# PEER layer step: 96 gathered and 192 dense tokens in place of 80 and 208

## The edit

The split between the two ways of treating a token moves: 192 dense tokens and 96 gathered ones, three full batches of 32. The table matmuls go from 416 and 208 columns to 384 and 192. The spreads are set closer (one in 4.29 units in place of 4.67); each token's value sum has a place of its own, where two followed each other before, and the last eight go in at every second unit. The gathered tokens' kept sums are multiplied by their gate in place, after each batch; the residual is loaded again when few value sums are left, and added later. The final sums of squares are taken partly between the last units, the last of them for one channel block alone. Further edits follow from the sizes: six blocks of 16 tokens in place of five in the preparation, and the sample tokens' key scores of the first two pairs put later.

```diff
-ND = 208
+ND = 192
 NGT = T - ND
 TBLKS = ND // TB
...
-NR = 64
-NT = NGT - NR
-ROWS = 2 * NR
+NT = 16
 BATCH_ENDS = (TS - 1, 2 * TS - 1, NGT - 1)
...
 def spread_unit(t):
-    return 14 * t // 3 - 20
+    return 408 * t // 95 - 20
...
 def token_unit(t):
-    return spread_unit((t | 1) + 9)
+    if t >= NGT - 8:
+        return spread_unit(NGT - 1) + 8 + 2 * (t - NGT + 8)
+    return min(spread_unit(t + 9), spread_unit(NGT - 1) + 7)
...
-            for i in range(5):
+            for i in range(6):
                 if i == 4:
                     pool.wait_ge(hs_turned, 1)
...
                         if t + 2 < NGT:
                             pool.wait_ge(token_used, t + 1)
                             gather(vg[t % 2], v_rows, t + 2, vg_in[t % 2])
-
-            pool.wait_ge(token_used, NGT)
-            pool.dma_start(x2[:, :, :].rearrange("p k t -> p (k t)"), spill_d).then_inc(x1_in, 16)
+                        if t == NGT - 6:
+                            pool.wait_ge(dots_done, NGT)
+                            pool.dma_start(x2[:, :, :].rearrange("p k t -> p (k t)"), spill_d).then_inc(x1_in, 16)
...
-            for k in range(4):
+            for k in range(5):
+                c0, c1 = (0, 4, 8, 12, 15)[k], (4, 8, 12, 15, 16)[k]
                 act.wait_ge(x2_ready, k + 1)
-                act.activation(sq[:, 4 * k:4 * k + 4, :], x2[:, 4 * k:4 * k + 4, :], ACT.Square).then_inc(sq_ready, 1)
+                act.activation(sq[:, c0:c1, :], x2[:, c0:c1, :], ACT.Square).then_inc(sq_ready, 1)
...
                 v_blocks(q + c // 4, c, 1, zb[:, c % 4, :], 0, GI).then_inc(unit_used, 1)
-
-            for k in range(2):
-                pe.wait_ge(sq_added, KC // 2 + k)
-                pe.matmul(vb[:, 0, 0:T], ones, sq[:, 4 * k, :], start=(k == 0), stop=False)
-            for k in range(8, KC):
-                if k % 4 == 0:
-                    pe.wait_ge(sq_ready, KC // 2 + 2 + k // 4)
-                last = pe.matmul(vb[:, 0, 0:T], ones, sq[:, k, :], start=False, stop=(k == KC - 1))
+                if c >= 13:
+                    k = c - 13
+                    pe.wait_ge(sq_added, KC // 2 + k)
+                    pe.matmul(vb[:, 0, 0:T], ones, sq[:, 4 * k, :], start=(k == 0), stop=False)
+
+            for k in range(12, 15):
+                if k == 12:
+                    pe.wait_ge(sq_ready, KC // 2 + 5)
+                pe.matmul(vb[:, 0, 0:T], ones, sq[:, k, :], start=False, stop=False)
+            pe.wait_ge(sq_ready, KC // 2 + 6)
+            last = pe.matmul(vb[:, 0, 0:T], ones, sq[:, 15, :], start=False, stop=True)
             last.then_inc(stat_ready, 1)
...
+            def gate_kept(i):
+
+                dve.wait_ge(ys_kept, i + 1)
+                y = y_kept[i][:, :, :].rearrange("p k (j t) -> p k j t", j=4)
+                gate = m_g5[:, :, 0:1].rearrange("p (j k) b -> p k j b", k=4)
+                mark(dve.tensor_tensor(y, y, gate.to_broadcast([P, 4, 4, TS]), ALU.mult))
+
+            def residual_kept():
+
+                dve.wait_ge(x1_in, 16)
+                for i in range(2):
+                    x = x2[:, :, ND + TS * i:ND + TS * i + TS].rearrange("p (j k) t -> p k j t", k=4)
+                    mark(dve.tensor_tensor(x, x, y_kept[i][:, :, :].rearrange("p k (j t) -> p k j t", j=4), ALU.add))
...
-                if n == token_unit(NGT - 1) + 14:
-                    residual_gathered()
+                for i in range(2):
+                    if n == token_unit(BATCH_ENDS[i]) + 6:
+                        gate_kept(i)
+                if n == token_unit(NGT - 1) + 4:
+                    residual_samples()
...
                 if n >= LAST_QUADS + 8:
                     settle()
+                    if n == LAST_QUADS + 8:
+                        residual_kept()
```

More of the change, by code:

```diff
@@ L306, in layer_kernel @@
     vg = [at(f"vg{b}", [P, D], F32, peer + 76160 + 8192 * b) for b in range(2)]
-    h_rows = [at(f"h_rows{b}", [P, 2, 512], F32R, (x_at + 14336, peer + 67968)[b]) for b in range(2)]
-    h_tail = at("h_tail", [P, 512], F32R, peer + 72064)
+    h_rows = [at(f"h_rows{b}", [P, 2, 512], F32R, (x_at + 14336, peer + 67968, peer + 72064)[b]) for b in range(3)]
     twice = [at(f"twice{i}", [P, KC, 2, NT], F32, zone + 45568 + 2048 * i if i < 4 else peer + 74112) for i in range(5)]
+    twice += twice[0:1]
     pick_tail = at("pick_tail", [P, 4, NT], F32R, peer + 97024)
     lo_rows = at("lo_rows", [P, 1], F32, peer + 97280)
-    ys = at("ys", [P, 512], F32, peer + 74112)
+    ys = at("ys", [P, 512], F32, peer + 49536)
     y_kept = [at(f"y_kept{b}", [P, 4, P], F32, peer + 92544 + 2048 * b) for b in range(2)]
     x2 = at("x2", [P, KC, T], F32, peer + 51584)
-    y_new = at("y_new", [P, KC, NGT], F32, peer + 76160)
+    y_new = at("y_new", [P, KC, TS], F32, peer + 76160)
     one1 = [at(f"one1_{b}", [P, 8, NK], F32, peer + 4096 * b) for b in range(2)]
     one2 = [at(f"one2_{b}", [P, 8, NK], F32, peer + 8192 + 4096 * b) for b in range(2)]
-    stage = [at(f"stage{b}", [P, NK, TB], F32, peer + (51712, 16640)[b]) for b in range(2)]
+    stage = [at(f"stage{b}", [P, NK, TB], F32, peer + (16640, 51712)[b]) for b in range(2)]
     G_first = at("G_first", [P, 2, TBLKS, GI * TB], F32, peer + 76160)
@@ L1141, in _ @@
                     act.wait_ge(hs_turned, 2)
-                    act.activation(h_tail[:, :], vb[:, 2, :], ACT.Copy).then_inc(hs_copied, 1)
+                    act.activation(h_rows[2][:, :, :], vb[:, 2:4, :], ACT.Copy).then_inc(hs_copied, 1)
                 if j < KC // 2 - 1:
@@ L1626, in q_pair, with sample_key_scores @@
                 project(pe, Q_WQ + j, j % 2, Z_WQ + 2 * j)
+            def sample_key_scores(j):
+                for hp in range(2 * j, 2 * j + 2):
+                    last = pe.matmul(vb[TS * (hp // 4):TS * (hp // 4) + TS, 3, NK * (hp % 4):NK * (hp % 4) + NK],
+                                     qpT[:, hp, SEQ:T], keysT[:, hp, :], start=True, stop=True)
+                return last
             def key_scores(j):
@@ L1635, in key_scores @@
                         at_hp = NK * (2 * tt + hp % 2)
[L1636 to L1639, removed]
+                        last = pe.matmul(vb[:, j % 2, at_hp:at_hp + NK], qpT[:, hp, P * tt:P * tt + P],
+                                         keysT[:, hp, :], start=True, stop=True)
+                if j >= 2:
+                    last = sample_key_scores(j)
                 last.then_inc(s_ready, 1)
@@ L1670, in _ @@
             pe.wait_ge(hs_split, 2)
-            turn_tokens(4, 2).then_inc(hs_turned, 1)
+            turn_tokens(4, 2)
+            turn_tokens(5, 3).then_inc(hs_turned, 1)
             key_scores(0)
@@ L1675, in _ @@
                 q_pair(j)
+                if j == 3:
+                    pe.wait_ge(hs_split, 3)
+                    sample_key_scores(0)
+                    sample_key_scores(1)
                 key_scores(j - 1)
@@ L1796, in spread_token @@
                 i, tt = t // NT, t % NT
-                rows = h_rows[i // 2][:, i % 2, :] if i < 4 else h_tail[:, :]
+                rows = h_rows[i // 2][:, i % 2, :]
                 for j in range(4):
@@ L2306, in _ @@
             for j in range(KC // 2):
+                if j == 3:
+                    dve.wait_ge(hs_copied, 3)
+                    dve.scalar_tensor_tensor(h_rows[2][:, :, :], vb[:, 2:4, :], lo_rows[:, 0:1],
+                                             h_rows[2][:, :, :].bitcast(F32), ALU.mult, ALU.subtract) \
+                        .then_inc(hs_split, 1)
                 if j >= 3:
@@ L2322, in _ @@
                                                  ALU.mult, ALU.subtract).then_inc(hs_split, 1)
[L2323 to L2326, removed]
                 if j < KC // 2 - 1:
@@ L2468, in column @@
                                   w_s[:, t:t + 1], ALU.is_equal, ALU.mult).then_inc(w_col_ready, 1)
-            def residual_gathered():
+            def gate_kept(i):
[8 more added lines that the diff above has]
+                    mark(dve.tensor_tensor(x, x, y_kept[i][:, :, :].rearrange("p k (j t) -> p k j t", j=4), ALU.add))
@@ L2472, in residual_gathered, with residual_samples @@
+            def residual_samples():
                 dve.wait_ge(ys_turned, 3)
-                dve.wait_ge(x1_in, 16)
                 for j in range(4):
[L2475 to L2485, removed]
+                    last = vb[:, 2, :].rearrange("p (k t) -> p k t", k=4)[:, :, TS * j:TS * j + TS]
+                    mark(dve.tensor_tensor(y_new[:, 4 * j:4 * j + 4, :].rearrange("p k (b s) -> p k b s", s=DS),
+                                           last.rearrange("p k (b s) -> p k b s", s=DS),
+                                           m_g5[:, 4 * j:4 * j + 4, 1:NC].unsqueeze(3).to_broadcast([P, 4, DB, DS]),
+                                           ALU.mult))
@@ L2486, in residual_gathered @@
                 settle()
-                mark(dve.tensor_tensor(x2[:, :, ND:T], x2[:, :, ND:T], y_new[:, :, :], ALU.add))
```

(9 more changed lines are left out.)

## The computation

```python
i1 = jnp.take_along_axis(si[:, :, 0], fi // PEER_TOPK, axis=-1)
i2 = jnp.take_along_axis(si[:, :, 1], fi % PEER_TOPK, axis=-1)
eid = (i1 * PEER_NKEYS + i2).reshape(TOK_BLOCK, PEER_HEADS * PEER_TOPK)
g = jax.nn.softmax(fv, axis=-1).reshape(TOK_BLOCK, PEER_HEADS * PEER_TOPK)
hid = jax.nn.gelu(jnp.einsum('td,ted->te', tb, u_tab[eid]).astype(jnp.float32), approximate=False)
return jnp.einsum('te,ted->td', (g * hid).astype(tb.dtype), v_tab[eid])
```

## Baseline

| | before |
|---|---|
| time, median of 3 runs | 2174.03 us (2169.22 to 2175.57) |
| profiled execution, its own time | 2169.87 us |
| its span | 2168.1 us |
| PE busy | 2102.4 us (97%) |
| weight loads busy (overlap PE) | 1886.7 us (87%) |
| VectorE busy | 1648.4 us (76%) |
| ScalarE busy | 920.5 us (42%) |
| moved by DMA | 673.39 MB, mean 311 GB/s |
| chain that ended last | PE 86%, VectorE 7%, DMA 4% |

### Its profile

The page is one execution under the profiler, slowest core; times in us unless marked ns, Lnnn a source line. Parts: engine busy times, 40 slices in busy tenths (PEclk is TensorE's granted clock), DMA queues, the critical chain, the costliest instruction groups (busy, mean ns, idle before and its releaser), DMA issues.

```text
span 2168.1 us, 36717 instructions
## 1 busy us (share of the span) xinstructions
PE 2102.4 (97%) x14918; PEld 1886.7 (87%) x14918; DVE 1648.4 (76%) x2663; ACT 920.5 (42%) x1100; POOL 330.4 (15%) x292
## 2 busy tenths in 40 slices
PE   6999999899999999999999999999999999999996
PEld 2888888688799999999998999889999999899996
DVE  3576999544566999788878888787888888876686
ACT  3343333633532248444434434444344444444444
POOL 0000001200000046011222222223222222210000
PEclk9999999999999999999999999999999999999998
DMA  9978885988744465798899899998899999988853
GB/s 400 386 279 309 307 301 196 394 328 320 312 172 147 152 232 210 272 338 309 332 375 354 334 383 369 361 369 357 361 371 367 373 362 380 361 325 305 298 199 122
DMA packets 113329, 673.39 MB, mean 311 GB/s; under 512 B 12336, under 2 KB 13744, under 8 KB 50320
## 3 DMA queue, kind: packets, MB, share of 16 engines
q1 hardware_dynamic: 77184, 444.63, 53.9%
q0 software_dynamic: 33648, 219.49, 25.9%
q10 hardware_dynamic: 2336, 6.98, 0.8%
HBM read 649.10 MB, written 21.95 MB: 310 GB/s over the span
## 4 chain that ended last, share of the span: by engine, by line
PE 86%; DVE 7%; DMA 4%; ACT 1%; issue 1%; POOL 0%; SPq 0%; DVEq 0%; ACTq 0%
PE vb L1775 18%; PE vb L1760 15%; PE vb L1777 7%; PE vb L1762 6%; PE zb L606 5%; PE zb L608 5%; PE zb L607 5%; PE vb L1812 3%; PE vb L1349 2%; PE vb L1726 2%; PE zb L590 2%; PE zb L1800 2%; PE zb L592 1%; PE zb L591 1%; PE zb L1702 1%; DVE lo L531 1%
## 5 line engine op out<-in xcount | busy, mean ns | idle before, releaser
L526 ACT ACTIVATE hi<-raw_two 128x1024 fp32r<-128x1024 f32 x624 | 652.0, 1057 | 874.3 <-PE zb L608 211.4
L531 DVE TENSOR_TENSOR lo<-raw_two,hi 128x1024 fp32r<-128x1024 f32 x624 | 760.0, 1223 | 330.5 <-ACT hi L526 327.9
L1760 PE MATMUL vb<-act_hl,hi 128*128 128x416 f32 x1728 | 524.1, 369 | 0.7 <-DVE lo L531 0.7
L1775 PE MATMUL vb<-w_rest,hi 128*128 128x416 f32 x1440 | 465.1, 367 | 0.0
L1762 PE MATMUL vb<-act_hl,lo 128*128 128x208 f32 x1620 | 419.9, 259 | 0.0
L1760 PEld LDWEIGHTS vb<-act_hl,hi 128*128 128x128 f32 x1728 | 318.6, 188 | 24.0 <-issue 19.5
L1777 PE MATMUL vb<-w_rest,lo 128*128 128x208 f32 x1200 | 310.1, 258 | 0.0
L1762 PEld LDWEIGHTS vb<-act_hl,lo 128*128 128x128 f32 x1620 | 309.1, 191 | 0.2
L1775 PEld LDWEIGHTS vb<-w_rest,hi 128*128 128x128 f32 x1440 | 270.8, 188 | 1.5
L606 PE MATMUL zb<-act_hl,hi 128*128 128x288 f32 x768 | 230.6, 300 | 0.0
L784 POOL DMA_INDIRECT ug<-in_u_rows,idx x80 | 124.1, 1551 | 698.0 <-DVE hid_s L2459 667.0
(11 more groups left out here) (325 smaller groups left out, 2941.4 us busy)
## 6 DMA issues: line engine op xcount, KB each, us to landing
raw_two<-in_v SPq DMA_DIRECT2D x128, 1024.0 KB, 8.2
raw_two<-in_u SPq DMA_DIRECT2D x112, 1024.0 KB, 8.3
raw_two<-in_w_in SPq DMA_DIRECT2D x40, 1024.0 KB, 6.0
ada_first<-in_w_ada SPq DMA_DIRECT2D x64, 512.0 KB, 9.4
ada_mid<-in_w_ada SPq DMA_DIRECT2D x64, 512.0 KB, 6.2
ada_late<-in_w_ada SPq DMA_DIRECT2D x64, 512.0 KB, 7.5
raw_two<-in_w_out SPq DMA_DIRECT2D x16, 1024.0 KB, 6.4
raw_two<-in_w_q SPq DMA_DIRECT2D x16, 1024.0 KB, 5.0
```

Source lines behind the costliest of these rows:

```text
L526: act.activation(hi[s][:, :], raw[4 * (q % 2) + s], ACT.Copy).then_inc(hi_ready, 1)
L531: dve.tensor_tensor(lo[4 * (q % 2) + s][:, :], raw[4 * (q % 2) + s], hi[s][:, :].bitcast(F32), ALU.subtract) \
L1760: last = pe.matmul(out[:, 0:2 * ND], w_h, act_hl[:, k, :, 0:ND], start=(k == 0), stop=(k == KC - 1))
L1775: last = pe.matmul(out[:, 0:2 * ND], v_h, w[:, e % 2, :, :], start=(e == 0), stop=(e == GI - 1))
```

## On the chip

The kernel now needs 0.81% less time.

The changed kernel took 2153.48 us (median of 6 runs, 2146.65 to 2164.80), against 2173.30 us before (6 runs beside them, 2169.22 to 2175.94): ratio 0.9919, 95% interval 0.9903 to 0.9936. It is about 20 us faster, where about 50 us were forecast.

What follows compares the result with a forecast made beforehand. The matrix engine was taken to set the pace, with transfers coming close to full use. Terms: 2174 - 82 (pairs) + 22 (tokens) + 20 (transfers) + 5 (last value rows) - 15 (ends) = 2124 us, range 2098 to 2155 us.

Steps and rivals of the forecast that it cites:

- a pair of table matmuls, 20 ns shorter: Streamed tables: at 0.48 ns a column, 48 fewer columns save 20 ns a pair, 82 us over 4096 pairs.
- 22 us for 16 more tokens: Gathered tokens: one spread and its share of two value sums cost about 1.4 us a token, 22 us added.
- 20 us lost to transfers: Table stretch: nearly full transfers let a group's period fall to 86 us, not 84, costing about 20 us over 13 groups.
- 5 us at the last eight value rows: Last eight tokens: buffer requests 10.5 us apart, landings 12.4 us, beside the reloaded residual; about 5 us of waiting.
- 15 us at the ends: Kernel ends: two gate groups fewer, narrower first units and a shorter tail save some 15 us.
- The strongest other side: Table stretch: transfers hold only 361 GB/s, a group takes 92 us, kernel ends near 2205 us; slower given 0.08.

## Looking back

### Why the forecast had the direction and missed the size

The forecast was 2174 - 82 + 22 + 20 + 5 - 15 = 2124 us, from a pair of table matmuls 20 ns shorter, 16 more gathered tokens, transfers that hold TensorE up, a wait for the last value rows, and small gains at the ends. 2153.5 us were measured. Term by term:

- **Step that failed: a pair of table matmuls, 20 ns shorter.** It was taken that a pair's 0.300 us is spent on its 208 + 416 columns, 0.48 ns each, so that 48 columns less on the two matmuls shorten it by 20 ns. The pair went to 0.287 us: 13 ns times 4096 pairs are 53 us, not 82. This is the main cause of the measured outcome: the 16 columns of the short matmul were free, and only the 32 of the long one paid, 0.41 ns each. Two runs show it. With the short matmul of the kernel before cut alone, from 208 to 96 columns, the pair stayed at 0.300 us and the time at 2169.8 us against 2171.8. With the long one cut alone, from 416 to 384, the pair took 0.2875 us, as after the change. What holds the short matmul's slot is seen in the weight loads (PEld), which run beside the matmuls. Before the change; with the short matmul at 96 columns; with the long matmul's weights at 64 columns in place of 128:

```profile
1303.08 0.19 PEld L1760 LDWEIGHTS vb<-act_hl,hi 128*128 128x128 f32 x1
1303.19 0.19 PEld L1762 LDWEIGHTS vb<-act_hl,lo 128*128 128x128 f32 x1
1303.38 0.19 PEld L1760 LDWEIGHTS vb<-act_hl,hi 128*128 128x128 f32 x1
```

```profile
1303.12 0.19 PEld L1760 LDWEIGHTS vb<-act_hl,hi 128*128 128x128 f32 x1
1303.23 0.19 PEld L1762 LDWEIGHTS vb<-act_hl,lo 128*128 128x128 f32 x1
1303.42 0.19 PEld L1760 LDWEIGHTS vb<-act_hl,hi 128*128 128x128 f32 x1
```

```profile
1303.55 0.14 PEld L1761 LDWEIGHTS vb<-act_hl,hi 128*64 128x64 f32 x1
1303.64 0.19 PEld L1764 LDWEIGHTS vb<-act_hl,lo 128*128 128x128 f32 x1
1303.83 0.13 PEld L1761 LDWEIGHTS vb<-act_hl,hi 128*64 128x64 f32 x1
```

  The load for the long matmul (hi) starts together with the short matmul. With 128 columns of weights the next load starts 0.11 us later, whether the short matmul streams 208 columns or 96 (on average from 1200 to 1800 us, 0.108 us in both traces), and the long matmul's part of the pair takes the other 0.192 us. With 96 columns the long matmul's record starts 0.04 us after the short one's, but lasts 0.42 us in place of 0.37, which fits a wait for its weights.
- **What the minimum is.** It is the load of the long matmul's weights. With these weights cut from 128 to 64 columns and all streamed columns kept, the next load came after 0.095 us on average, the pair fell to 0.285 us and the kernel to 2132.7 us. Then the short matmul's own columns set its slot: 0.095 us for 208 and 0.192 us for 416 are both 0.46 ns a column. So before the change the load asked for 0.108 us where the 208 columns asked for 0.095, and narrowing them could win nothing; after it the pair is 0.108 + 0.179 us. The run with narrow weights also halved the output's partitions, but the 0.108 us stand in the traces with whole outputs. The Trainium skill, "TensorE: Matmul & The Clock Gate", section "Back-to-back issue gap", says that in a stream of weight loads and matmuls both set the spacing; the trace agrees, with the load setting 0.108 us of each pair and the long matmul 0.192. Its section "LDWEIGHTS (loading the stationary operand)" gives the columns of the weights divided by 1.2 as the load's nanoseconds, from which an estimate for 128 columns is 107 ns; the trace has 108 from one load's start to the next.
- **Mis-sized: 22 us for 16 more tokens.** A token was priced at 1.4 us, from one spread and half of a pair of value sums. Between the first spread and the last value sum a token costs 1.60 us before and 1.67 after. The table matmuls around such a block pay too: the one ahead of it has 0.19 us to the next start in place of 0.10, the first one behind it 0.29 in place of 0.20. And a value sum that stands alone, as all do after the change, takes 0.99 us, in a pair 0.93, which the forecast put at nothing. 96 x 1.67 - 80 x 1.60 = 32 us.
- **Mis-sized: 20 us lost to transfers.** The DMA share did rise to 0.97 to 0.99 as forecast, but PE stood still for value rows only 5.7 us in all, and with every second gather of value rows left out the changed kernel was 5 us faster (2148.7 us, the intervals overlap). So the nearly full share did not hold TensorE up while the gathers came evenly. The step also put the period of a group of 32 units at 88.5 us before and 86 after (and its 2 us in each of 13 groups are 26, not 20); between the same two marks it was 87.0 us (1114.6 us for 410 units) and 85.8 (1153.1 for 430). That the value sums one by one even out the gathers was right and worth more than was thought: with the value sums in pairs again, as before the change, PE waited 34.5 us for value rows and the kernel took 2175.9 us, slower than before the change. Without the even placement the other savings were lost.
- **Right in size, by half of its reason: 5 us at the last eight value rows.** The forecast let each of them land after 12.4 us where the buffers leave 10.5. Six of the eight landed after 5.5 to 6.8 us. The one long wait, 5.0 us, came behind the reload of the residual, which the forecast had named beside them: it was issued at 2038.7 us and took 14.0 us, and the two gathers issued next took 15.1 and 14.2 us.
- **Mis-sized: 15 us at the ends.** The profiled span fell by 23.2 us. Pairs -53, tokens +32 and added waits +3 leave 5 us for everything else: the stages before the first spread are shorter beyond their pairs (512 matmul records there went from 208 to 192 columns, and 128 of them in a row took 20.97 us in place of 22.67), and the last piece of the sums of squares is smaller. Versions with the same work ahead of it had their first spread anywhere from 915.2 to 922.7 us, so no finer share is given.

The sum so mended is -53 + 32 + 3 - 5 = -23 us for the profiled execution; its last term is the remainder, not a measurement. The medians fell by 20 us, and where the other 3 went stays open. That the median fell by 5 us with gathers left out points to waits for rows, which is argued, not shown. That the forecast missed by only some 29 us is partly luck: pairs, tokens and ends were taken 49 us too low together, and the two terms for transfers 22 us too high.

The strongest other side, transfers that hold their 361 GB/s and a kernel slower by 30 us, did not come: they moved 385 to 392.

### What to carry to other kernels

Before pricing a cut of columns by the pace of a mixture, look at the weight loads in the same trace: where the next load starts later than the matmul beside it needs for its own columns (0.108 against 0.095 us here), cutting those columns brings nothing. Cut one matmul of the pair alone to see which one pays. When buffers are few and the transfers nearly full, place their users evenly; value sums two in a row cost this kernel 22 us, more than the whole change brought.

### What the runs showed of the hardware that was not expected

Gathering 64 rows in place of 128 made the transfers slower, not faster: 62 MB in 200 us at a share of 1.00, where the changed kernel moved 77 MB at 0.97, and 1 MB of a streamed table landed after 12.0 in place of 8.6 us. The Trainium skill, "DMA: Bandwidth & Descriptors", section "The descriptor swizzle", says that in a transfer to 128 partitions engines 0 to 7 write partitions 0 to 63, by half of the ports; a gather that crowds there would fit the 310 GB/s at a full share, but that is argued: no run here shows which engine or port was full.

With the value sums in pairs again, after PE had waited 3.0 us for value rows across the border of two stretches of 10 us, the granted clock stood at a mean of 0.83 in the second of them, between its levels of 1.2 and 2.4 GHz, and 49 matmuls went through in place of 71: a short wait for data cost more than its own length.
